# Expert rounds with seats fixed by parity and rows scattered through DRAM, and first weights of four kinds of phases loaded one phase ahead

## The edit

Experts: even experts sit in the first half of a round, odd ones in the second, each seat working through its own list in order, so that the items of one expert follow each other in its seat. A weight is loaded only when a seat begins a new expert; how many loads must have landed is read from a table made by the plan. The one-hot gather is gone: the plan computes the row of each chosen (token, expert) pair, GpSimd scatters the tokens' rows to DRAM with eight indirect DMAs, and each round loads its 128 rows and turns them with eight transposes. That DRAM buffer is zeroed once, in the first layer's second attention; the output buffer's zeroing goes to the second layer's.

Phases: the first weights of four kinds of phases are loaded during the phase in front, into a slot of their own: heads in (layer 0), merge by w_pa (both layers), merge by w_pb (both), merge by w_pc (layer 0, with one slot more).

```diff
+class Early:
+    def __init__(self, chip, ctx, name, load, slot_cols, apart):
+        self.apart = apart
+        self.slot = ctx.enter_context(chip.nc.sbuf_tensor(f"early_{name}", [P, slot_cols], F32, side="right"))
+        self.pieces, self.landed = load(self.slot), [c.at(c.total + 16) for c in chip.early_landed]
+        self.counts = chip.early_landed
+    def start(self, st):
+        @st.block.sync
+        def _(sp):
+            for (dst, src), count in zip(self.pieces, self.counts):
+                sp.dma_start(dst, src).then_inc(*count.inc(16))
...
-def phase(chip, st, loads, jobs, slots=2, banks=8, slot_cols=DC * 512, after=None):
+def phase(chip, st, loads, jobs, slots=2, banks=8, slot_cols=DC * 512, after=None, early=None):
+    n_early = 0 if early is None else 1
+    ahead = 1 if n_early and early.apart else 0
+    weights = [early.slot] if n_early else []
+    weights += [st.sb(f"w{i}", [P, slot_cols]) for i in range(min(slots, len(loads)) + ahead - n_early)]
...
     def piece(i, n):
+        if i < n_early:
+            return early.landed[n]
...
-        for i, load in enumerate(loads):
-            if i >= n_slots:
+        for i in range(n_early, len(loads)):
+            if i >= n_slots + ahead:
                 sp.wait_ge(*done(last_job[i - n_slots]))
...
 # attention: the early load stands behind the side loads in SyncE's program
+        if early is not None:
+            early.start(st)
...
 # first_layer
+            early.open("merge_a", cols_of(io["w_pa"][l], 0, 2 * P), 4 * 2 * P)
             attention(chip, "mla_attention", q, k, lambda h, j: v[:, j, h, :], QK_A, o_fm, gate,
-                      side=(fm, gate_jobs(fm, w_in, COL["ga"], sg)), scratch=merged)
+                      side=(fm, gate_jobs(fm, w_in, COL["ga"], sg)), scratch=merged, early=early["merge_a"])
...
+        early.open("merge_shift", cols_of(io["w_pb"][l], 0, 4 * P), DC * 256)
         attention(chip, "fox_attention", fox_q, fox_k, lambda h, j: fox_v[:, j, h, :], HD, o_fm, fox_gate, decay=(cum, decay),
-                  side=(fm, gate_jobs(fm, w_in, COL["gb"], sg)), cleared_rows=chip.expert_rows if l == 0 else None)
+                  side=(fm, gate_jobs(fm, w_in, COL["gb"], sg)), cleared_rows=(chip.expert_in, chip.expert_rows)[l], early=early["merge_shift"])
...
 # rwkv
+        if l + 1 < DEPTH:
+            early.open("merge_out", cols_of(io["w_pc"][l], 0, 2 * P), 4 * 2 * P, apart=True)
...
 # merge_and_shift
-        moved, done = phase(chip, st, work.loads, work.jobs, slots=3, banks=7, slot_cols=DC * 256, after=wup_first)
+        moved, done = phase(chip, st, work.loads, work.jobs, slots=3, banks=7, slot_cols=DC * 256, early=early)
+        st.block.sync(wup_first)
...
 # merge_and_out
-        for job in work.fm(o_fm, io["w_pc"][l], 0, DC, add_in, "dve")[4:]:
+        for job in work.fm(o_fm, io["w_pc"][l], 0, DC, add_in, "dve", per_load=2)[4:]:
...
 SLOTS = 64
-ITEMS = 2 * SEQ // SLOTS + EXPERTS + 4
+ROUNDS = 32
+ITEMS = 2 * ROUNDS
...
 # plan
+        link(dve.tensor_scalar(blocks[:, :], blocks[:, :], 1.0, None, ALU.max))
+        for seat in range(2):
+            link(dve.tensor_tensor_scan(last[:, seat::2], chip.ones[:, 0:E // 2], blocks[:, seat::2], 0.0, ALU.mult, ALU.add))
+        dve.tensor_tensor(first[:, :], last[:, :], blocks[:, :], ALU.subtract).then_inc(*placed.inc())
...
+        dve.tensor_copy(row_of[:, :], rowf[:, :]).then_inc(*rows_placed.inc())
...
+        link(dve.tensor_tensor(row[:, N_AT:N_AT + 1], last[0:1, E - 1:E], last[0:1, E - 2:E - 1], ALU.max))
...
 # item_experts, SyncE
+            def load_rows(q):
+                sp.dma_start(xs[:, :], h_rows[bass.ds(q * P, P), :]).then_inc(*rows_loaded.inc(16))
+            def load(name, w, free, loaded, p, seats):
+                src = io[name].rearrange("l e a n -> (l e) a n")
+                with sp.Fori(*seats) as s:
+                    e = sp.value_load(counts[0:1, bass.ds(p * 2 + s + EXPERT_AT, 1)], min_val=0, max_val=EXPERTS - 1)
+                    sp.wait_ge(*free.at(p + 1))
+                    sp.dma_start(w[:, bass.ds(s, 1), :, :].rearrange("p o k n -> p (o k) n"),
+                                 src[bass.ds(e + i * EXPERTS, 1), :, :].rearrange("o (p k) n -> p (o k) n", p=P)).then_inc(*loaded.inc(16))
+            sp.wait_ge(*h_rows_written)
+            load_rows(0)
+            sp.wait_ge(*gathered.at(1))
+            load_rows(1)
+            n = rounds_of(sp)
             with sp.Fori(1, n) as p:
...
+                load("moe_w_gate", wg, gate_done, gate_loaded, p, seats)
+                load("moe_w_up", wu, up_done, up_loaded, p, seats)
+                sp.wait_ge(*gathered.at(p + 1))
+                load_rows(p + 1)
+                load("moe_w_down", wd, down_done, down_loaded, p, seats)
...
 # item_experts, TensorE
-                pe.wait_ge(*picked.at(q + 1))
+                pe.wait_ge(*rows_loaded.at(16 * q + 16))
                 pe.wait_ge(*filled.at(q + 1))
                 for k in range(DC):
-                    ins = product(pe, B[6 + k // 4][:, (k % 4) * P:(k % 4 + 1) * P],
-                                  [(h[:, t, k * P:(k + 1) * P], pick[:, t, :, :].rearrange("p a s -> p (a s)")) for t in range(TILES)])
+                    ins = pe.transpose(B[6 + k // 4][:, (k % 4) * P:(k % 4 + 1) * P], xs[:, k * P:(k + 1) * P], chip.ident)
...
 # experts
+                @st.block.gpsimd
+                def _(pool):
+                    pool.wait_ge(*rows_placed.at(1))
+                    for at in range(2 * TILES):
+                        pool.indirect_dma_start(out=h_rows, out_offset=bass.IndirectOffsetOnAxis(ap=row_of[:, at:at + 1], axis=0),
+                                                in_=h[:, at % TILES, :], in_offset=None).then_inc(*written.inc(16))
...
 # first_block
+        early = EarlyWeights(chip)
+        early.open("heads", first_heads(io, 0), DC * 512)
+        first_norm(chip, x, fm, gains(0), landed, consts_landed, early["heads"])
```

More of the change, by code:

```diff
@@ L241, in __init__, with open, __getitem__, close @@
         self.load, self.pairs, self.out, self.who, self.move, self.first, self.ahead = load, pairs, out, who, move, first, ahead
-def phase(chip, st, loads, jobs, slots=2, banks=8, slot_cols=DC * 512, after=None):
-    weights = [st.sb(f"w{i}", [P, slot_cols]) for i in range(min(slots, len(loads)))]
-    n_slots = len(weights)
+class Early:
[9 more added lines that the diff above has]
+                sp.dma_start(dst, src).then_inc(*count.inc(16))
+class EarlyWeights:
+    def __init__(self, chip):
+        self.chip, self.held = chip, {}
+    def open(self, name, load, slot_cols, apart=False):
+        ctx = ExitStack()
+        self.held[name] = Early(self.chip, ctx, f"{name}_{Stage.serial}", load, slot_cols, apart), ctx
+    def __getitem__(self, name):
+        return self.held[name][0] if name in self.held else None
+    def close(self, name):
+        self.held.pop(name)[1].close()
+def phase(chip, st, loads, jobs, slots=2, banks=8, slot_cols=DC * 512, after=None, early=None):
[3 more added lines that the diff above has]
+    weights += [st.sb(f"w{i}", [P, slot_cols]) for i in range(min(slots, len(loads)) + ahead - n_early)]
+    n_slots = len(weights) - ahead
+    def slot(i):
+        return i if i < ahead else ahead + (i - ahead) % n_slots
     landed = [[st.count("piece_landed") for _ in range(2)] for _ in weights]
@@ L255, in phase @@
             last_job[job.load] = g
-    pieces = [load(weights[i % n_slots]) for i, load in enumerate(loads)]
+    pieces = [load(weights[slot(i)]) for i, load in enumerate(loads)]
     def piece(i, n):
-        return landed[i % n_slots][n].at(16 * sum(len(pieces[j]) > n for j in range(i % n_slots, i + 1, n_slots)))
+        if i < n_early:
+            return early.landed[n]
+        begun = [j for j in range(n_early, i + 1) if slot(j) == slot(i)]
+        return landed[slot(i)][n].at(16 * sum(len(pieces[j]) > n for j in begun))
     def moved(g):
@@ L290, in _ @@
             else:
-                todo = job.pairs(weights[job.load % n_slots])
+                todo = job.pairs(weights[slot(job.load)])
                 for n, (lhsT, rhs) in enumerate(todo):
@@ L568, in attention @@
 def attention(chip, name, q, k, v, dk, out, gate=None, causal=True, scale=1.0, bias=None, masks=None, mix=None, decay=None,
-              side=None, cleared_rows=None, scratch=None):
+              side=None, cleared_rows=None, scratch=None, early=None):
     steps, pairs = HEADS * TILES, HEADS // 2
@@ L1038, in heads_in @@
         first_up_on_dve.ahead = norm_low
-        moved, _ = phase(chip, st, work.loads, work.jobs, slots=2)
+        moved, _ = phase(chip, st, work.loads, work.jobs, slots=2, early=early)
         @st.block.vector
@@ L1094, in merge_and_fox_heads @@
         spread = st.count("decay_spread")
-        phase(chip, st, work.loads, work.jobs, slots=3, banks=7, slot_cols=DC * 256)
```

(114 more changed lines are left out.)

94 lines of the change are left out of this document (42 added, 52 removed).

## What the kernel has to compute

```python
# first block, one layer
merged = (sigmoid(g_a) * (o_a @ w_pa[l]) + sigmoid(g_b) * (o_b @ w_pb[l]) + sigmoid(g_c) * (o_c @ w_pc[l]))
x = x + merged @ w_out[l]

# second block, experts (N_EXPERTS = 32, TOP_E = 2, D_EXPERT = 512)
expert_id = (g_sel * EXPERTS_PER_GROUP + e_sel).reshape(-1)      # two of each token
def expert_block(args):
    xb, e = args
    return (silu(xb @ w_gate[e]) * (xb @ w_up[e])) @ w_down[e]
y_rows = lax.map(expert_block, (x_rows, block_expert)).reshape(n_rows, d)
y_rows = y_rows * row_gate[:, None]
out = zeros((n_tok + 1, d)).at[row_token].add(y_rows)[:n_tok]
```

## Where the time went without the edit

| | |
|---|---|
| median of 3 runs | 4123.36 us (4121.28 to 4138.25) |
| the profiled execution's own time | 4129.7 us |
| its span | 4127.8 us |
| mean granted clock | 0.94 |
| PE (TensorE) busy | 3641.8 us (88%) |
| DVE (VectorE) busy | 1727.8 us (42%) |
| ACT (ScalarE) busy | 740.4 us (18%) |
| POOL (GpSimd) busy | 176.1 us (4%) |
| moved by DMA | 704.48 MB, mean 171 GB/s |

### Its profile

One profiled execution on the slowest core, in us unless ns is written; L12 is line 12 of the kernel. 1 busy time (PEld: TensorE's weight loads), 2 busy tenths in 40 slices (PEclk: granted clock), 3 DMA queues, 4 the chain that ended last, 5 costly groups with the idle time before them and its releaser, 6 DMA issues. The chain is left out here.

```text
span 4127.8 us, 40648 instructions
## 1 busy us (share of the span) xinstructions
PE 3641.8 (88%) x15948; PEld 1967.4 (48%) x15948; DVE 1727.8 (42%) x3164; ACT 740.4 (18%) x1439; POOL 176.1 (4%) x239
## 2 busy tenths in 40 slices
PE   7998899988899889988889799999589698799995
PEld 4453434884445443388544544444234344554442
DVE  3235556674233554667547310111459626211102
ACT  1132213000113321300011111111231413111111
POOL 0001010001000001000100000000000300000000
PEclk9999999999999999999999799999789899899998
DMA  2215341004121235100512299999450411599996
GB/s 94 74 41 199 124 159 51 1 1 145 51 82 41 67 123 161 51 1 1 183 61 101 122 397 429 429 429 429 153 166 5 122 49 58 240 430 428 429 429 271
DMA packets 200436, 704.48 MB, mean 171 GB/s; under 512 B 21512, under 2 KB 100872, under 8 KB 172656
## 3 DMA queue, kind: packets, MB, share of 16 engines
q1 hardware_dynamic: 174384, 610.25, 38.2%
q0 software_dynamic: 25920, 92.47, 6.3%
HBM read 655.92 MB, written 46.74 MB: 170 GB/s over the span
## 5 line engine op out<-in xcount | busy, mean ns | idle before, releaser
L296 PE MATMUL bank<-fm,w 128*128 128x512 f32 (+1 forms) x1024 | 443.4, 594 | 6.5 <-DMA w<-in_ab_w_in 6.5
L296 PEld LDWEIGHTS bank<-fm,w 128*128 128x128 f32 (+1 forms) x1024 | 191.4, 188 | 256.7 <-issue 248.1
L378 PEld LDWEIGHTS bank<-pick,normed 128*128 128x128 f32 x2368 | 272.2, 195 | 36.1 <-issue 28.4
L2701 PE MATMUL bank<-experts_wd,hidT 128*64 128x512 f32 x1120 | 248.0, 595 | 45.1 <-ACT hidT L2744 45.1
L378 PE MATMUL bank<-pick,normed 128*128 128x128 f32 x2368 | 279.2, 280 | 7.2 <-DVE pick L2753 7.2
L2772 DVE TENSOR_TENSOR y<-bank,mod 128x512 f32<-128x512 f32 x70 | 45.1, 686 | 528.4 <-PE bank L2701 528.4
L676 PE MATMUL bank<-fm,side_w 128*128 128x512 f32 x512 | 251.1, 616 | 6.9 <-DMA side_w<-in_w_in 5.6
L2701 PE MATMUL bank<-experts_wu,hs 128*64 128x512 f32 x1120 | 247.4, 594 | 10.8 <-DMA experts_wu<-in_moe_w_up 10.8
L2701 PE MATMUL bank<-experts_wg,hs 128*64 128x512 f32 x1120 | 246.4, 592 | 2.5 <-ACT hs L2734 2.5
L296 PE MATMUL bank<-w,fm 128*128 128x512 f32 (+1 forms) x512 | 214.8, 582 | 14.8 <-DMA w<-in_w_in 14.8
L296 PE MATMUL bank<-o_fm,w 128*128 128x512 f32 x384 | 181.5, 637 | 47.4 <-DMA w<-in_w_pb 18.9
(11 more groups left out here) (466 smaller groups left out, 4951.1 us busy)
## 6 DMA issues: line engine op xcount, KB each, us to landing
experts_wg<-in_moe_w_gate SPq DMA_DIRECT2D x70, 2048.0 KB, 15.8
experts_wu<-in_moe_w_up SPq DMA_DIRECT2D x70, 2048.0 KB, 18.3
experts_wd<-in_moe_w_down SPq DMA_DIRECT2D x70, 2048.0 KB, 14.5
ada_w<-in_ada_w POOLq DMA_DIRECT2D x96, 512.0 KB, 4.9
w<-in_w_in SPq DMA_DIRECT2D x48, 512.0 KB, 4.3
w<-in_w_in SPq DMA_DIRECT2D x20, 1024.0 KB, 7.3
expert_rows<-y POOLq DMA_DIRECT2D x35, 512.0 KB, 10.4
side_w<-in_w_in SPq DMA_DIRECT2D x32, 512.0 KB, 3.9
```

The source lines that it names most:

```text
L296: ins = pe.matmul(bank, lhsT, rhs, start=(n == 0), stop=(n == len(todo) - 1))
L378: last = pe.matmul(out, lhsT, rhs, start=(n == 0), stop=(n == len(pairs) - 1))
L2701: ins = pe.matmul(bank[rows, :], lhs[:, k, rows], weights[s][:, k, cols], start=(k == 0), stop=(k == chunks - 1))
```

## Expected

Transfers were taken to set the pace of the expert rounds (DMA share 1.01 at 429 GB/s), with TensorE close behind at 95% busy. Terms of -10, +12 and -30 us summed to -28 us, so 4095 us, range 4060 to 4128.

## Timing with the edit

The kernel needs nearly the same time, 0.18% less.

The changed kernel takes 4118.81 us (median of 20 runs, 4109.87 to 4127.58) where the kernel before took 4125.66 us (20 runs beside them). The ratio is 0.9982, with a 95% interval of 0.9976 to 0.9988: 0.18% or some 7 us faster, less than the half per cent from which the prediction counted a gain. The profiled execution took 4119.11 us; its span is 4117.4 us.

What follows compares the result with a forecast made beforehand.

Steps and rivals of the forecast that it cites:

- What binds the rounds: Expert rounds: transfers set the pace; full rounds go from 30.5 to 31.8 us, rounds where a seat keeps its expert to about 24.
- The rounds stay 35, or parity adds some: Expert rounds of both layers together: 35 as before, or up to three more because seats are fixed by parity.
- The term of the rounds: Expert rounds: longer full and shorter half-loaded rounds give no gain; each layer's last round ends some 5 us earlier, -10 us.
- The term of the start: Ahead of each layer's first round: eight scatters and a load of rows, partly covered by the shorter plan, +6 us a layer, +12.
- the wait of the scatters: Ahead of the first expert round: eight scatters land after some 6 us each while the first weights fill the queues.
- case for the other side: Experts: three more rounds (some +35 us net) and scatters queued behind weights (+15 us a layer) eat the 30 us; 4150 us.
- The term of the early weights: Phase starts at w_pb, w_pa, one w_pc and w_in: early weights remove 47 us of TensorE waits, of which 30 are counted.
- the drain of the stage in front: Phase starts: part of each TensorE wait is this drain, so 30 of the 47 us were taken as gain.
- The sum and the chances: Whole kernel: -28 us in sum; faster by over 0.5% 0.60, within 0.5% 0.32, slower 0.08.

## Review

### Why the prediction was half right: the pace of the rounds held, three terms were off and one was missing

The main cause of the outcome: in stages that transfers bind, the change trades bytes for bytes. Loading the weights of an expert once, and not in every round in which its seat (its half of the PE array) keeps it, saves 55 us (measured by loading them in every round again: 4171.3 us against 4118.8). The same change loads the input rows from DRAM in every round, which costs 33 us (measured by leaving those loads out behind the first two rounds of a layer: 4083.0 us), and it puts the scatters of those rows into the engines behind the first weights. That delays the first round by 13.0 and 13.7 us in the two layers, 26.6 us together. Each was measured singly from the changed kernel, so they need not add up, but they nearly cancel (-55 + 33 + 26.6 = +4.6); in the profiles the two expert stages together came out 2.6 us shorter than before. Without the early weights the kernel is 0.21% slower than before (4133.5 us against 4123.5 of the runs beside it). The early weights turn that into 0.18% faster.

Below, a gap is the time from one round's silu of the gate product to the next round's; in a full round both seats load new weights.

- *What binds the rounds* (the prediction: transfers, 429 GB/s, full rounds growing from 30.5 to 31.8 us, rounds in which only one seat loads about 24 us). Right behind the first rounds of a layer: gaps before 30.6 us, full gaps after 31.8 in the mean, gaps with one seat's loads down to 23.6, and six rounds load one seat only, as it had counted. The eight transposes took 1.1 us at the full clock, where it had estimated 2.5. That TensorE lost its gather, 7.5 us a round, did nothing for these full rounds. The Trainium skill, page "DMA: Bandwidth & Descriptors", section "Where 436 GB/s comes from", gives a ceiling of 435 GB/s for the 16 ports of the on-chip memory. The trace agrees: both kernels' rounds moved 428 to 429 GB/s, within 2% of it.
- *The rounds stay 35, or parity adds some* (the prediction left it open up to three). There are 35 stores of an output tile after, as before.
- *The term of the rounds: no gain in the gaps, -10 us at the two last rounds.* Too small. The gaps gave -11.9 and -3.4 us and the last rounds -7.1 and -6.9, -29 us together. The step that missed is that every full round was taken to be bound by transfers. Before the change the first six gaps of each layer took 29.9 us, with no wait of TensorE for weights in them, so transfers did not hold them up. Of these, the first gained: when its gate product starts, the engines have little left to do (DMA share 0.19 from 2367 to 2376.5 us after the change). It went from 29.9 to 23.6 us in both layers, also when all weights were loaded again, so there the lost gather counts in full: 13 of the 15 us.
- *The term of the start: +12 us for two layers.* Too small by half: +26.6. The step that missed is the wait of the scatters. They were taken to land after some 6 us each, a figure read from indirect loads at the end of a stage; in the changed kernel they landed after 14.1 us in the median, and after 4.4 with the down weights out of the way. The size of the queue explains it, which the prediction named only as its case for the other side. Ahead of the first gate product 12.6 MB of weights and 4.2 MB of scattered rows moved, 16.8 MB or 39 us at 429 GB/s, before the rows were loaded back; that load was issued 43.9 us after the first weight. Taking the 4.2 MB of down weights out of the way brought the first rounds 9.8 and 9.7 us forward and the whole kernel to 4099.4 us. The Trainium skill, page "Trainium Kernel Development and Optimization", section "Key Constraints", says that transfers issued by SyncE, ScalarE and GpSimd all run on the same 16 DMA engines and interleave. The trace agrees: scatters issued by GpSimd, last at 2345.7 us, could be read back only at 2360.6, behind loads that SyncE had issued at 2317 to 2320.
- *The term of the early weights: 30 of 47 us of waits.* Half of it: 16 us in the times. The step that missed is "the drain of the stage in front", taken at a third of the wait. It is half: of six waits, 47 us in all, some 4 us each are drain and barrier and stay (23.8 us in six waits); at the merge by w_pa it was 4.08 of 6.70 us. An early load can win only the rest, 23 us. Of that, the starts by w_pb and w_pc won some also with the early weights taken out (28.9 us instead of 33.9 in four waits), by the other edits there.
- *The missing term.* The prediction put at nothing what the rest of the change does ahead of the experts. Two of TensorE's waits there grew by 9 us: for the side weights of an attention (5.6 us before, 10.7 after) and for the sums of the modulation rows (1.0 and 4.8). They stand so without the early weights too (10.9 and 4.7), so they do not come from them. The new wait for side weights lies in the attention of the second layer in which the output buffer is now zeroed; that the zeroing causes it is not shown.
- *The sum and the chances.* The terms were -30, +12 and -10, and came out near -16, +26.6 and -29. With the 9 us of new waits, and 5 us won at w_pb and w_pc without early weights, that would be -15; the profiles, in which the stretch between the two expert stages, untouched by the change, happened to be 4 us longer, show -10.4, and the times -7. That the time lies in the range is partly luck: misses of opposite sign cancelled, and the kernel before, at 4125.7 us, lies in it as well. The change was called faster by over half a per cent with a chance of 0.60, and it stayed within.

With the down weights behind the scatters the first silu still comes 3.1 and 3.9 us later than before (50.0 and 49.6 us after the stage's start against 46.9 and 45.7). The rows split that: the first gate product starts 1.2 and 2.1 us later, and from there to the silu it takes 9.0 us instead of 7.1 in both layers. What stays open is the cause of either part; the clock, below, fits the second, and no run takes it apart.

### What to carry to other kernels

Where a stage runs at the engines' full rate (share 1.01 here), cost a change in bytes per round first, everything that it newly sends through DRAM included; work taken off another engine paid only in the rounds that are not full and in the first gap of each layer. A prefetch that is not needed first should not stand ahead of a small transfer that the next step waits for: moving 4.2 MB of weights behind the scatter was worth 18 us, more than the whole change. And a wait that ends with a load is not the load's price: cut off the drain and the barrier before counting on an earlier load.

### What the runs showed of the hardware that was not expected

The clock at the first gate product was another one. In both kernels the granted clock was at 0.50, the lower of its two levels (1.2 GHz), while routing and plan began (2329 to 2340 us before, 2317 to 2330 after). Before, the one-hot gather (10.3 us) ran right in front of the first gate product; the clock rose during it (0.75 from 2358 to 2368.6 us) and was 1.00 from 2368.6 to 2375.8, and the first silu followed 7.1 us after the first gate product (2368.65 to 2375.78 us). After, eight transposes of 1.97 us stand there behind an idle time of 25.8 us; the clock is 0.50 in the whole stretch from 2317 to 2367 us and still so to 2371.5, in the midst of the gate products, then 0.98. The first silu follows 9.3 us after the first gate product (2367.24 to 2376.57 us), so 2.2 of the 13.0 us by which the first round came later arose there. In the kernel with the down weights moved, where the idle time is 16.3 us, TensorE's timeline has the first round's 32 gate products at 9.0 us:

```profile
2350.75 1.97 PE L2766 MATMUL bank<-consts,xs 128*128 128x128 f32 x8 [16.34 <-DMA xs<-expert_in]
2353.89 8.96 PE L2774 MATMUL bank<-experts_wg,hs 128*64 128x512 f32 x32 [1.18 <-ACT hs L2808]
```

In the rounds themselves TensorE now waited for weights, the clock of the stretch from 2500 to 2600 us was 0.92 instead of 1.00, and gate products of 592 ns took up to 1116 ns; as the bytes set the length of the full rounds (31.8 us, as worked out from them), no cost of it shows there.
